# A two-layer decoder step on eight cores: the first stage planned anew, and half of the squares pre-added at the pre-norms

## What was changed

Constants of the plan change. `X_GATE` ties the load of group 0's second tile to the first weight block instead of the sixth. `PN1` puts the pre-norm of that tile into the program after block 0 instead of block 1. `JA` is how many FFN weight blocks are fetched between the two copies of the output projection. `XCB_URGENT` takes the bf16 copy of the convolution out of ScalarE's urgent work in group 0. The simulated queue of the weights runs at 170 KB per us instead of 190 up to 65 us (`DMA_FIRST`), and a change of activation table may be held back for 5 us instead of 4 up to 130 us (`HOLD_RAMP`). The seeds are other ones. With `PRE_HALF` the pre-norms, other than the first one of group 0, add the first four squared chunks into one on VectorE (`fold`, two instructions), and the sum takes five matmuls instead of eight. In the output projections the squares are written ahead of the scaled copy.

```diff
-JA = 4
-X_GATE = 5
+JA = 2
+X_GATE = 0
 O_GATE = 1
 W_GATED = 1
-SKEW = 7
+SKEW = 8
 PRE_FOLD = 0
-PRE_HALF = 0
+PRE_HALF = 1
 STRONG = 0
-XCB_URGENT = 1
+XCB_URGENT = 0
...
-PN1 = 1
+PN1 = 0
...
+DMA_FIRST = 170e3
...
-SEEDS = (5674, 0, 66879, 58223, 55177, 31453, ...)
+HOLD_RAMP = 5
+RAMP = 130.0
+SEEDS = (97594, 40420, 94052, 50292, 20598, 41042, ...)
...
-                    if load and s - n.ready > TABLE_HOLD:
+                    if load and s - n.ready > (TABLE_HOLD if s > RAMP else HOLD_RAMP):
...
                 rate = DMA_RATE[e]
+                if e == "pool" and at < RAMP / 2:
+                    rate = DMA_FIRST
...
-            fetch(0, range(W_FF0, W_FF0 + JA))
+            fetch(0, range(W_FF0, W_FF0 + min(JA, JF)))
             fetch(0, range(W_RGO, W_FF0))
-            fetch(0, range(W_FF0 + JA, W_FF0 + JF))
+            fetch(0, range(W_FF0 + min(JA, JF), W_FF0 + JF))
...
+                ACTF(lambda h=h, m=m: SQ[:, sq.i + h, m % 4, 0:sz], bank(b, sz), AF.Square, sz, [b()], [sq(m // 2 / 2)])
                 ACTF(lambda h=h, m=m: Y[:, yq.i + h, m % 4, 0:sz], bank(b, sz), AF.Identity, sz, [b()] + PK, [yq(h)], ptr=1, scale=pcol(m, post_row))
-                ACTF(lambda h=h, m=m: SQ[:, sq.i + h, m % 4, 0:sz], bank(b, sz), AF.Square, sz, [b()], [sq(m // 2 / 2)])
```

More of the change, by code:

```diff
@@ L173 @@
 TABLE_HOLD = 4
-SEEDS = (5674, 0, 66879, 58223, 55177, 31453, 73573, 91806, 63942, 23177, 18211, 40162, 75721, 54175, 84685, 95062)
+HOLD_RAMP = 5
+RAMP = 130.0
+SEEDS = (97594, 40420, 94052, 50292, 20598, 41042, 73422, 32762, 88235, 95560, 8152, 90123, 29593, 76705, 9253, 71989)
 SPREAD = 12
```

## What the kernel has to compute

```python
def _rmsnorm(x, w):
    y = x * lax.rsqrt(jnp.mean(x * x, axis=-1, keepdims=True) + EPS)
    return y * w

def _rglru_block(x, ...):
    gate, xr = split(x @ w_in)
    xc = causal_conv4(xr) + conv_b
    r, ig = sigmoid(xc @ ga_w + ga_b), sigmoid(xc @ gx_w + gx_b)   # 4 blocks of 256
    a = exp(-8 * r * softplus(-lam))
    h[t] = a[t] * h[t-1] + sqrt(1 - a[t]**2) * (ig * xc)[t]
    return (h * gelu(gate)) @ w_out

def _shortconv_block(x, ...):
    bg, cg, v = split(x @ w_in)
    return (bg * causal_conv3(cg * v)) @ w_out

def _swiglu(x, wg, wu, wd):
    return (silu(x @ wg) * (x @ wu)) @ wd

for i in range(2):
    m = (_rglru_block, _shortconv_block)[i](_rmsnorm(x, norm_mix_pre[i]))
    x = x + _rmsnorm(m, norm_mix_post[i])
    f = _swiglu(_rmsnorm(x, norm_ffn_pre[i]))
    x = x + _rmsnorm(f, norm_ffn_post[i])
```

## Where the time went without the edit

| | |
|---|---|
| time, median of 3 runs | 1540.64 us (1539.75 to 1541.24) |
| the profiled execution | 1541.4 us |
| its span, slowest of 8 cores | 1539.5 us (the others 1532.5 to 1538.1) |
| PE, busy | 1472.9 us, 96% of the span |
| DVE, busy | 759.5 us, 49% |
| ACT, busy | 765.3 us, 50% |
| chain that ended last | PE 87%, DVE 5%, DMA 5%, ACT 2% |
| waits of PE | for weights 23.0 us, for squares 19.6 us, for the normalized tile 6.6 us |

### One profiled run, no edit

How to read it: one execution, slowest core, us unless ns; L and a number is a source line. 1 busy time by engine, 2 the same in 40 slices (tenths; PEclk the granted TensorE clock), 3 DMA queues, 4 the chain that set the end, 5 groups by cost and what they waited for, 6 DMA issues and landing times.

```text
span 1539.5 us, 23721 instructions; the slowest of 8 cores (1532.5 to 1539.5 us)
## 1 busy us (share of the span) xinstructions
PE 1472.9 (96%) x9480; PEld 927.7 (60%) x9480; DVE 759.5 (49%) x1322; ACT 765.3 (50%) x1275; POOL 158.8 (10%) x304
## 2 busy tenths in 40 slices
PE   5688999999999999999999999999999999999996
PEld 2344566666566666666666666666666666666664
DVE  4686321376577622732147677872452226664213
ACT  4787312435679844621243579884551133453122
POOL 1011010101011101011010101110101100111100
PEclk9698999999999999999999999999999999999998
DMA  9588795537886566959382869654959726485901
GB/s 173 110 136 140 118 168 94 87 65 134 162 131 125 95 127 122 198 86 165 52 139 54 154 131 148 120 101 93 182 124 157 138 46 113 83 147 82 169 12 76
DMA packets 48206, 182.98 MB, mean 119 GB/s; under 512 B 5344, under 2 KB 5344, under 8 KB 47584
## 3 DMA queue, kind: packets, MB, share of 16 engines
q0 software_dynamic: 43200, 157.31, 61.7%
q1 hardware_dynamic: 4896, 24.16, 4.7%
HBM read 329.58 MB, written 9.14 MB: 220 GB/s over the span
## 4 chain that ended last, share of the span: by engine, by line
PE 87%; DVE 5%; DMA 5%; ACT 2%; issue 1%; POOL 0%; SPq 0%; DVEq 0%; POOLq 0%; ACTq 0%
PE PS L527 87%; DMA WR<-wts 4%; DVE AR L483 2%; DVE HNT L483 1%; DVE Y L483 1%; ACT SQ L483 1%; DVE X L483 1%; ACT AR L483 1%; ACT L483 0%; DMA X<-xin 0%; ACT RSTD L483 0%; DVE G L483 0%; POOL WR L488 0%; ACT Y L483 0%; ACT SIL L483 0%
## 5 line engine op out<-in xcount | busy, mean ns | idle before, releaser
L527 PE MATMUL PS<-HNT,WR 128*128 128x355 bf16 (+4 forms) x6144 | 968.9, 318 | 31.2 <-DMA WR<-wts 23.0
L527 PEld LDWEIGHTS PS<-HNT,WR 128*128 128x128 bf16 x6144 | 604.4, 99 | 384.7 <-DMA WR<-wts 25.9
L527 PE MATMUL PS<-AR,WR 128*128 128x355 bf16 (+1 forms) x2304 | 360.1, 314 | 2.3 <-ACT AR L483 2.3
L527 PEld LDWEIGHTS PS<-AR,WR 128*128 128x128 bf16 x2304 | 222.7, 97 | 131.2 <-ACT AR L483 5.7
L488 POOL DMA_DIRECT2D WR<-wts x300 | 158.6, 531 | 1300.2 <-PE PS L527 1257.7
L483 DVE TENSOR_TENSOR AR<-SIL,PS 128x355 bf16<-128x355 f32 (+1 forms) x264 | 135.4, 523 | 309.7 <-PE PS L527 286.2
L483 ACT ACTIVATE SIL<-PS 128x355 f32<-128x355 f32 (+1 forms) x264 | 120.4, 466 | 317.8 <-PE PS L527 309.3
L483 ACT ACTIVATE Y<-PS,PST 128x355 f32<-128x355 f32 (+1 forms) x192 | 106.7, 556 | 253.4 <-PE PS L527 253.4
L483 ACT ACT_TABLE_LOAD x118 | 151.4, 1283 | 3.1 <-PEq L409 1.1
L483 DVE TENSOR_TENSOR Y<-Y,RSTD 128x1420 f32<-128x1420 f32 (+2 forms) x50 | 78.5, 1574 | 101.2 <-ACT RSTD L483 101.1
L483 DVE TENSOR_TENSOR SQ<-SQ 128x710 bf16<-128x710 bf16 (+3 forms) x72 | 33.8, 469 | 182.2 <-ACT SQ L483 181.3
(11 more groups left out here) (46 smaller groups left out, 433.3 us busy)
## 6 DMA issues: line engine op xcount, KB each, us to landing
WR<-wts POOLq DMA_DIRECT2D x300, 512.0 KB, 9.3
yout<-X SPq DMA_DIRECT2D x10, 710.0 KB, 10.3
Y<-xin SPq DMA_DIRECT2D x8, 710.0 KB, 10.3
HNT<-xin SPq DMA_DIRECT2D x4, 1420.0 KB, 12.7
X<-xin SPq DMA_DIRECT2D x4, 355.0 KB, 6.0
X<-xin SPq DMA_DIRECT2D x2, 710.0 KB, 12.7
yout<-X SPq DMA_DIRECT2D x4, 355.0 KB, 2.3
PST<-pst SPq DMA_DIRECT2D x1, 460.0 KB, 8.2
```

Source lines behind the costliest of these rows:

```text
L527: return e.matmul(out(), now(lhsT), now(rhs), start=a, stop=z)
```

## Forecast, written ahead of the run

TensorE was taken as the limit from 154 us on, with a ramp before it bound by the weights' arrival and VectorE's chain. 1540.6 less 9 (squares) and 6 (ramp) gave 1525.6, predicted as 1526 us, range 1514 to 1538.

## On the chip

Run time stayed within half a per cent, down by 0.21%.

| | before | after |
|---|---|---|
| time, median of 13 runs each | 1541.12 us | 1537.84 us |
| ratio after to before | | 0.9979, 95% interval 0.9971 to 0.9987 |
| the profiled execution | 1541.4 us | 1535.84 us |
| its span, slowest of 8 cores | 1539.5 us | 1534.3 us |
| PE, busy | 1472.9 us | 1461.8 us |

The kernel is 3.3 us faster; 15 us were forecast. TensorE does lose 11 us of busy time, but it is idle for 6 us more.

The account below looks back on a forecast made before the run.

Parts of the forecast that it names:

- The first stage: First 154 us: loading the second tile earlier frees weight slots earlier, counted as 6 us of TensorE's 42.7 us idle.
- The work of the squares: At 22 of the 24 pre-norms: 66 of 264 matmuls against ones go, 10.1 us of TensorE time, counted as 9 us.
- The step that failed: From 154 us on: nearly all of the squares' 10.1 us falls where TensorE has no slack; 9 us counted as gained.
- The rival that was named: Ramp: second tile's load starves first tile's blocks, planned order no longer fits; some 14 us lost, 1545 us; slower: 0.07.
- Seeds and skew: New seeds and squares written ahead of the scaled copy: under 1 us together; skew 8 gives the same order as 7.

## Afterwards

### Why the prediction was wrong

The forecast was 1526 us, 15 us faster; measured were 1537.8 us against 1541.1, a ratio of 0.9979 (0.9971 to 0.9987).

**The main cause of the small gain.** The change takes some 15 us out (6.2 us up to the end of the first stage, 9.2 us by the shorter norms behind it), and the new order of instructions gives as much back: at three places behind the first stage TensorE stands still or runs slowly for 5.0, 3.6 and 6.1 us, 14.7 us together, which it did not do there before. At two of them an FFN unit of the first tile is placed ahead of the second tile's output projection and waits about 4 us for its weights. At the third a sum on VectorE is placed 10 us after its data had landed, and TensorE runs out of work. The 3.3 us that were measured are about what smaller differences add up to (3.1 us), waits for weights of the kernel before that went, 2.9 us, among them. With one ordering rule added for the first two places, which takes no work away, all three went and the kernel took 1524.0 us (ratio to before 0.9890, 0.9874 to 0.9905): the forecast size, and 13.8 us below the kernel after.

**The first stage: right in size.** The forecast counted 6 us from the earlier second tile, which frees weight slots earlier. The traces show the 608th matmul with weights 6.2 us earlier, and 4.8 us with the first stage changed and the squares left as they were. The weight queue's stop up to 74.8 us is as long as before (27.8 us against 24.5) but ends at 63.5. No run changed the constants of this stage one at a time, so which of them does it is not shown.

**The work of the squares: right in size.** 66 matmuls at 0.153 us were counted as 10.1 us. TensorE's busy time fell by 11.1 us, and single norms show as steps of 0.46 us.

**The step that failed.** The prediction took these 10 us as gained, "nearly all of it where TensorE has no slack". It held the order of instructions fixed and put a new order in the later stages at nothing, and in this kernel the order isn't fixed: the plan is made anew from the estimated times, and picks at each step what can start first. Shorter norms led it to another order, and that order rests on estimates of shared transfers which the chip doesn't meet. The weight blocks that TensorE waited for landed 16.2 and 14.1 us after their issue, where the plan has 10.4 and 8.2; the stores that held the sum in the plan landed after 12.0 and 13.0 us, where it has 25.7 and 25.6. With the squares alone put into the kernel before, old seeds and all, the same three waits are there, and the kernel is slower than before (1.0080, 1.0038 to 1.0122). Taken out of the kernel after, they cost only 2.7 us (1540.5 us). Neither shows a gain of 10.

**What the plan itself says.** The runs show the order, not the choice; the choice can be worked out from the kernels, since the plan is arithmetic. At the first place TensorE is free for its next work at 362.2 us of the plan's time, 1.9 us before the projection's input is to be ready, so the plan takes another unit. In the kernel before it is free 0.9 us after that input. With the squares alone in the kernel before it is 1.9 us early again. The plan's last instruction ends at 1515.5 us for the kernel before and at 1513.3 for the kernel after: by its own times the change was worth 2.2 us, and not 15, before anything was measured. The stop at the third place is in it, with 6.5 us; the two waits for weights are not.

**The rival that was named.** The prediction did see an order that no longer fits as the way to lose, with 7% for a slower kernel, but in the first stage. It came in the later stages, where the kernel was thought to have no slack and so nothing to wait for.

**Seeds and skew.** They were called worth under 1 us. No run changed the seeds alone; the squares alone, with the old seeds, show the same three places. A skew of 7 or 8 gives the same planned order, as the prediction said.

### What to carry to other kernels

Where the order of a kernel is planned from estimates, a saving of work is one effect and the new order is another, of the same size; look at the end time that the plan itself gives, and compare the progress of the two kernels matmul by matmul, before the saving is credited. A wait that the profile puts down to a transfer may be a fault of order: look whether other work that was ready, or soon would be, stood behind the waiting instruction, and put it first. Estimates that decide an order should be set to landings measured with the other queue busy.

### What was not expected of the hardware

A wait of 4 us costs TensorE more than its length. After one of 4.0 us that ended at 381.0 us the granted clock was 0.50, the level of 1.2 GHz, from 382.0 to 385.3 us, and 16 matmuls took 4.07 us instead of 2.60. At the start of the last group a wait of 1.72 us was followed by eight matmuls 0.5 us apart, the pace at which VectorE wrote the chunks of the normalized tile (eight in 4.07 us). The granted clock was 1.00 up to 1149.9 us and 0.50 from 1150.0 to 1153.3. So some 6 us were lost there, of which the wait itself is less than a third.

Loads and stores that share the engines with the weight queue landed faster than the plan's 60 KB per us and slower than with that queue empty: a load of 1.45 MB took 13.7 us, which is 106 KB per us, and stores of 0.73 MB took 12.0 and 13.0 us, where the same stores near the end of the kernel took 4.2 and 3.1 us. A weight block that was the last of three, issued beside loads of x, landed after 16.2 us.
